# The opening of a two-block transformer kernel in another order: input, its norm and the first modulation panels

## The diff under test

The input is split over the two load queues and goes ahead of the panels: its first half is the second load on SyncE's queue, its second half the first on ScalarE's. The first weight panel goes behind the constants, and the second one waits until modulation panel 7 has landed. TensorE turns the input before it does any modulation panel, and does the norm's first transposes before panel 7. VectorE does the four tiles of the norm after panels 0 and 2, and panels 4, 5, 6 after them. ScalarE keeps the four tiles before it splits weight panel 0. Panels 2 to 4 of the modulation get a place in the memory that `hlo` takes later, since `y` is now written by the norm while they are in use.

```diff
     hhi = sb("hhi", [KD, TT], F32R)
+    with ExitStack() as s:
+        early_mods = sb("early_mods", [3, PANEL], F32, s)
     hlo = sb("hlo", [KD, TT], F32R)
...
-    FIRST_MODS = [mraw[:, 0, :], mraw[:, 1, :]] + [y_whole[:, PANEL * n:PANEL * (n + 1)] for n in range(3)] + [mod5[:, :], mraw[:, 0, :], mraw[:, 1, :]]
+    FIRST_MODS = [mraw[:, 0, :], mraw[:, 1, :]] + [early_mods[:, n, :] for n in range(3)] + [mod5[:, :], mraw[:, 0, :], mraw[:, 1, :]]
...
         sp.dma_start(par[:, :], io["par"][:, 0:NPAR]).then_inc(*up("par_in", "all", 16))
+        sp.dma_start(xin[:, 0:4, :], io["xT"].rearrange("(k p) t -> p k t", p=P)[:, 0:4, :]).then_inc(*up("xT_in", by=16))
+        sp.dma_start(cst[:, :], io["cst"]).then_inc(*up("cst_in", "all", 16))
         sp.dma_start(raw[:, 0, :], io["panels"][0]).then_inc(raw_loaded[0], 16)
-        sp.dma_start(cst[:, :], io["cst"]).then_inc(*up("cst_in", "all", 16))
-        sp.dma_start(xin[:, :, :], io["xT"].rearrange("(k p) t -> p k t", p=P)).then_inc(*up("xT_in", "all", 16))
         for k in range(6, 8):
             sp.wait_ge(*at(("first_added0", "first_read1")[k - 6], "all"))
             sp.dma_start(FIRST_MODS[k], io["mod_panels"][k]).then_inc(*up(f"first_mod{k}", "in", 16))
+        sp.wait_ge(*at("first_mod7", "in"))
         sp.dma_start(raw[:, 1, :], io["panels"][1]).then_inc(raw_loaded[1], 16)
...
+        act.dma_start(xin[:, 4:8, :], io["xT"].rearrange("(k p) t -> p k t", p=P)[:, 4:8, :]).then_inc(*up("xT_in", "all", 16))
         for k in range(6):
             act.dma_start(FIRST_MODS[k], io["mod_panels"][k]).then_inc(*up(f"first_mod{k}", "in", 16))
...
         for t in TILES(L):
             b = 2 * (t % 2)
-            if t == 0:
-                split(0)
             act.wait_ge(*at("x_in", t))
             act.activation(x[:, t, :], ps[:, b:b + 2, :].rearrange("p a n -> p (a n)"), ACT.Copy).then_inc(*up("x_kept", t))
             C.name("x_new", ("n0", t), *C.labels[("x_kept", t)])
+        split(0)
...
-        for k in (0, 2, 4, 5, 6):
+        first_mod(0)
+        first_mod(2)
+        norm_stats("n0")
+        for k in (4, 5, 6):
             first_mod(k)
-        dve.wait_ge(*at("first_added2", "all"))
-        dve.wait_ge(*at("first_read3", "all"))
-        dve.wait_ge(*at("first_added4", "all"))
-        norm_stats("n0")
...
-        first_mod(1)
-        first_mod(3)
-        pe.wait_ge(*at("ones", "all"))
-        for k in (0, 2, 4):
-            first_sum(k)
         pe.wait_ge(*at("cst_in", "all"))
         pe.wait_ge(*at("xT_in", "all"))
         for t in TILES(L):
             ...
             ins.then_inc(*up("x_in", t))
+        first_mod(1)
+        first_mod(3)
+        pe.wait_ge(*at("ones", "all"))
+        for k in (0, 2):
+            first_sum(k)
+        norm("n0")
         first_mod(7)
-        first_sum(5)
+        for k in (4, 5):
+            first_sum(k)
         first_sum(6).then_inc(mod_used, 8)
-        norm("n0")
```

## What the kernel has to compute

```python
def rmsnorm(x, g):
    xf = x.astype(jnp.float32)
    y = xf * lax.rsqrt(jnp.mean(xf * xf, axis=-1, keepdims=True) + EPS)
    return (y * g.astype(jnp.float32)).astype(x.dtype)

def modulate(h, shift, scale):
    return h * (1 + scale[:, None, :]) + shift[:, None, :]

def sandwich(x, fn, g_pre, g_post, shift, scale, gate, res_w):
    h = modulate(rmsnorm(x, g_pre), shift, scale)
    y = rmsnorm(fn(h), g_post)
    return x + res_w * gate[:, None, :] * y

def first_block(x, c, w_ada, b_ada, ...):
    c_act = jax.nn.silu(c)
    for l in range(DEPTH):
        mod = (c_act @ w_ada[l] + b_ada[l]).reshape(b, N_SUB, 3, D_MODEL)
        ffn1 = lambda h: swiglu(h, ffn1_w_gu[l], ffn1_w_down[l])
        ...
        x = sandwich(x, ffn1, norm_pre[l, 0], norm_post[l, 0], mod[:, 0, 0], mod[:, 0, 1], mod[:, 0, 2], 0.5)
        ...
    return x
```

## Where the time went without the edit

| what | us or share |
| --- | --- |
| median of 3 runs | 3996.68 (3994.33 to 3997.38) |
| TensorE busy | 3796.5 us, 95% |
| VectorE, ScalarE, GpSimd busy | 54%, 34%, 37% |
| DMA share of the stretches 0 to 10, 10 to 20, 20 to 30, 30 to 40 us | 0.82, 1.02, 1.03, 0.70 |
| TensorE busy in 30 to 40, 40 to 50, 50 to 60 us | 9.26, 6.13, 10.00 us |
| granted clock in the same three stretches (1.00 is 2.4 GHz) | 0.91, 0.50, 0.90 |
| `xT` (2 MB), from issue to landing | 25.8 us |
| panels 6 and 7 of the modulation on SyncE's queue, from issue to landing | 17.1 us (median) |
| scaling one tile of the norm on VectorE | 0.16 and 0.75 us |

### Its profile

One profiled execution on the slowest core, in us unless ns is written; L12 is line 12 of the kernel. 1 busy time (PEld: TensorE's weight loads), 2 busy tenths in 40 slices (PEclk: granted clock), 3 DMA queues, 4 the chain that ended last, 5 costly groups with the idle time before them and its releaser, 6 DMA issues.

```text
span 3994.4 us, 50578 instructions
## 1 busy us (share of the span) xinstructions
PE 3796.5 (95%) x19252; PEld 3168.7 (79%) x19252; DVE 2154.3 (54%) x2983; ACT 1371.4 (34%) x1831; POOL 1483.0 (37%) x1012
## 2 busy tenths in 40 slices
PE   8999897999998999999999989999899999999999
PEld 7888685877886878888888778888687888777887
DVE  5555746126776371367732267777636368524334
ACT  3222644243223252272232342222325272334223
POOL 2555341435664302203433224444230305553443
PEclk9999999999998999999999999999899999999999
DMA  5555221224442101101121123333120202222222
GB/s 211 180 192 185 85 85 43 96 84 158 158 158 95 60 11 47 54 1 53 64 74 65 62 90 123 125 122 125 57 70 15 86 1 95 95 96 83 95 95 84
DMA packets 57658, 367.41 MB, mean 92 GB/s; under 512 B 5792, under 2 KB 12192, under 8 KB 14112
## 3 DMA queue, kind: packets, MB, share of 16 engines
q1 hardware_dynamic: 42064, 271.11, 19.9%
q10 hardware_dynamic: 15440, 94.12, 6.4%
HBM read 363.11 MB, written 2.10 MB: 91 GB/s over the span
## 4 chain that ended last, share of the span: by engine, by line
issue 61%; POOL 29%; PE 9%; POOLq 0%; DVE 0%; ACT 0%; DVEq 0%; ACTq 0%
POOL b_wlo L623 29%; PE ps L1838 3%; PE ps L1840 3%; PE ps L1839 3%; POOLq L637 0%; DVE b_y L1304 0%; POOLq L639 0%; DVE b_x L1308 0%; DVE b_y L1361 0%; PE ps L1914 0%; ACT b_whi L664 0%; PE ps L1901 0%; ACT b_xout L730 0%; DVE b_small L1306 0%; POOLq L623 0%
## 5 line engine op out<-in xcount | busy, mean ns | idle before, releaser
L623 POOL TENSOR_TENSOR b_wlo<-b_raw,b_whi 128x512 fp32r<-128x512 f32 x1008 | 1482.8, 1502 | 2490.9 <-ACT b_whi L664 2490.9
L1838 PE MATMUL ps<-b_hhi,b_whi 128*128 128x512 f32 x3032 | 1119.7, 369 | 22.1 <-POOL b_wlo L623 12.9
L1839 PE MATMUL ps<-b_hlo,b_whi 128*128 128x512 f32 x3032 | 1111.1, 366 | 0.0
L1840 PE MATMUL ps<-b_hhi,b_wlo 128*128 128x512 f32 x3032 | 1110.0, 366 | 0.0
L664 ACT ACTIVATE b_whi<-b_raw 128x2048 fp32r<-128x2048 f32 x252 | 481.5, 1911 | 896.4 <-PE ps L1840 872.0
L1838 PEld LDWEIGHTS ps<-b_hhi,b_whi 128*128 128x128 f32 x3032 | 574.5, 189 | 127.3 <-issue 23.0
L1839 PEld LDWEIGHTS ps<-b_hlo,b_whi 128*128 128x128 f32 x3032 | 574.7, 190 | 93.2 <-issue 1.4
L1840 PEld LDWEIGHTS ps<-b_hhi,b_wlo 128*128 128x128 f32 x3032 | 574.2, 189 | 93.7
L1361 DVE TENSOR_TENSOR b_y<-ps,b_y 128x512 f32<-128x512 f32 x496 | 335.5, 689 | 239.7 <-PE ps L1840 239.5
L1838 PE MATMUL ps<-b_whi,b_dhi 128*128 128x512 f32 x992 | 392.9, 396 | 0.1
L1839 PE MATMUL ps<-b_wlo,b_dhi 128*128 128x512 f32 x992 | 392.3, 396 | 0.0
(11 more groups left out here) (308 smaller groups left out, 4769.3 us busy)
## 6 DMA issues: line engine op xcount, KB each, us to landing
b_raw<-panels SPq DMA_DIRECT2D x252, 1024.0 KB, 4.8
b_mraw<-mod_panels ACTq DMA_DIRECT2D x78, 1024.0 KB, 5.0
b_y<-mod_panels ACTq DMA_DIRECT2D x3, 1024.0 KB, 16.3
b_xin<-xT SPq DMA_DIRECT2D x1, 2048.0 KB, 25.8
b_mraw<-mod_panels SPq DMA_DIRECT2D x2, 1024.0 KB, 17.1
b_crow<-par ACTq DMA_DIRECT2D x2, 1024.0 KB, 5.0
b_rope<-rope ACTq DMA_DIRECT2D x4, 512.0 KB, 3.6
outT<-b_xout SPq DMA_DIRECT2D x4, 512.0 KB, 3.6
```

Source lines behind the costliest of these rows:

```text
L623: ins = pool.tensor_tensor(wlo[:, s, c], raw[:, s, c], whi[:, s, c].bitcast(F32), ALU.subtract)
L1838: pe.matmul(out, a[0], b[0], start=first, stop=False)
L1839: pe.matmul(out, a[0], b[1], start=False, stop=False)
L1840: return pe.matmul(out, a[1], b[0], start=False, stop=last)
```

## Forecast, written ahead of the run

The opening was taken to bound the kernel, with VectorE becoming its path: first modulated tile at about 42 us, 1.5 us earlier, plus 1 to 2 us behind it, together about 3 us of 3997; predicted 3994 us, 3988 to 4000.

## Timing with the edit

Change in run time: +0.20%.

The changed kernel takes 4005.34 us (median of 17 runs, 4000.54 to 4008.06) against 3997.38 us before (17 runs, 3991.96 to 3999.44) on the same chips. The ratio is 1.0020, with a 95% interval of 1.0013 to 1.0027: slower by 8 us, where 3 us less had been forecast. The profiled execution took 4007.35 us, with a span of 4005.5 us.

The account below looks back on a forecast made before the run.

Parts of the forecast that it names:

- Bounded by the opening, one to one: Whole kernel: only the first 60 us change, and what they win or lose reaches the end about one to one.
- Panels 0 and 2: VectorE's opening: panel 0 lands about 11.5 us, done 15.5; panel 2 lands not before about 19, ends near 25, slowed by GpSimd.
- four tiles of the norm, 3.7 us, to about 29: VectorE after panel 2, which ends near 25 us: the norm's four tiles take 3.7 us, ending at about 29.
- Panels 4, 5, 6, 12 us: VectorE after the norm: these three modulation panels take 12 us, ending at 41 us.
- sum and scale: Opening, after panels 4, 5, 6 end at 41 us: done at about 42, when the first modulated tile comes.
- What lay behind the tile: After the first modulated tile: GpSimd's second low part no longer runs beside VectorE's low parts, worth 1 to 2 us.
- The rival: Opening: panel 2 at 22 us or later, VectorE ends at 46, TensorE at 0.50 clock; about 4002 us; slower given 0.05.

Follow-up runs that it names:

- the input really first: Changed kernel with the constants loaded first and ScalarE's queue issuing no modulation panel until both input halves had landed; 4000.58 us, ratio to before 1.0001 to 1.0019.

## Review

### Why the prediction was wrong

Forecast were 3994 us (3988 to 4000) and the first modulated tile, ScalarE's first write of the modulated input, at about 42 us (43.53 before). The kernel took 4005.34 us, and the tile came at 54.40.

**Bounded by the opening, one to one: right.** TensorE's first low-part products came 8.53 us later (68.20 against 59.67 us), the kernel 8.0 us later. In six variants the products started 5.0 to 17.2 us later than before, and the medians rose by 1.8 to 16.0 us in about the same order. Behind the start of these products the eight profiled executions took 3927.8 to 3937.3 us, with 3934.7 before and 3937.3 changed, so a difference of a few us between two variants need not come from the opening.

**Panels 0 and 2: the first right, the second too cautious.** Panel 0 was expected at 11.5 us and came at 11.27. Panel 2 was expected not before 19 and done at 25; it came at 17.63 and was done at 21.6, with GpSimd not yet at work.

**The step that failed: "four tiles of the norm, 3.7 us, to about 29".** It let the norm follow panel 2 without a wait and priced the landing of the input nowhere: since the input stood in front of panel 0, which was expected at 11.5 us, it was taken to be there by then. I took the place in the queue for the order of landing. The input's half on SyncE's queue, third in order of issue, took 16.5 us to land; the constants behind it, which hold the identity that turns the input, landed at 20.9 us. The reciprocal of the first tile started at 32.40 us after 10.77 us of idle VectorE, and the norm ended at 37.5: 8.5 us behind the forecast (10.8 for the wait and 1.1 for slower tiles, less 3.4 that panel 2 was early).

**The main cause of the 8 us** is this late input, in an order in which both engines have to wait for it. VectorE idled 10.77 us with the norm ahead of its panels 4, 5 and 6; TensorE began at 20.95 us with the turning, where before it had begun at 12.18 us with a panel. Three runs show it, with the engines' order as changed and the loads moved:

| turning of the input starts | VectorE idle before the norm | first modulated tile | median us |
| --- | --- | --- | --- |
| 28.16 (loads as before the change) | 20.30 | 61.70 | 4012.25 |
| 20.95 (the change) | 10.77 | 54.40 | 4005.34 |
| 10.55 (panels held until the input had landed) | none | 49.37 | 4000.58 |

From 20.95 to 28.16 the tile follows one to one. In the last row it follows only by half, since VectorE's own work binds, and holding the panels makes panel 0 start at 16.49 instead of 11.27 us. Late panels do not explain the table: in the first row panel 0 starts at 7.41 us and the tile is the latest, in the last at 16.49 and the tile is the earliest.

The late input is not all of the 10.87 us. With the input really first the tile is still 5.8 us later than before; there panels 2 and 6 of VectorE ran beside GpSimd and took 7.38 and 7.14 us instead of 3.61 each. Part of the 10.77 us is the way from the turning to the norm: 11.45 us from its start to the first reciprocal, 9.47 before, since the change puts ScalarE's split of weight panel 0 (1.91 us, from 27.81) in between; no run moved that split alone. And the loads alone, with the engines in the order of before, already put the tile off by 6.7 us (to 50.21): VectorE's panel 4, behind which TensorE turns the input in that order, came 4.1 us later and took 7.34 us instead of 3.61 beside GpSimd, whose weight panel landed at 25.30 instead of 11.67 us.

The order has a share of its own: with the norm behind the panels on both engines, and all else as changed, the tile came at 50.71 us and the kernel took 3997.97 us. With VectorE's order alone put back it came at 58.45 us, because TensorE's queue still held a landed panel and three sums behind the norm.

**Why the input lands late: two queues with rows of unlike length.** The DMA share was 1.02 from 10 to 20 us, so no rate was lost; it went to the panels. Most of the 3219 packets of the first 70 us lie in two classes: 1408 (1680 less 272) from 2 KB to under 8 KB, and 1539 (3219 less 1680) of 8 KB or more. The input's rows are 512 fp32 numbers, 2 KB, the panels' 2048 numbers, 8 KB. After the first half of the input had landed, at about 8 us, ScalarE's queue brought three panels, 3 MB, by 17.63 us, while SyncE's queue was still bringing the one MB of the other half (to about 17.7). With the panels held back the same half took 8.7 us instead of 16.5. With the identity moved in front of the half, the half took 18.7 us, and the turning began only 0.45 us earlier.

It is not that ScalarE's queue goes first whatever it carries. In the kernel before, both queues carried panels of 8 KB rows for a while, and there they were even:

```profile
6.71 0.22 ACT L794 ACTIVATE b_csil<-b_par 128x24 f32<-128x24 f32 x1 [0.93 <-DMA b_par<-par]
7.41 0.35 DVE L1261 TENSOR_SCALAR b_macc<-b_mraw,b_csil 128x256 f32<-128x256 f32 x1 [6.39 <-DMA b_mraw<-mod_panels]
...
11.67 1.91 ACT L664 ACTIVATE b_whi<-b_raw 128x2048 fp32r<-128x2048 f32 x1 [4.73 <-DMA b_raw<-panels]
...
12.18 6.96 PE L1871 MATMUL ps<-b_csil,b_mraw 128*128 128x1 f32 x32 [12.18 <-DMA b_mraw<-mod_panels]
```

SyncE's weight panel landed 5.0 us after the parameters in front of it in the queue, ScalarE's panel 1 landed 4.8 us after panel 0. The parameters themselves (293 KB in rows of 2.3 KB) took 5.9 us beside ScalarE's panels, and 3.5 in the changed kernel, beside the other half of the input. No run changes the length of the rows alone.

The Trainium skill, page "DMA: Bandwidth & Descriptors", section "Queues, rings and completion order", states that a DMA engine goes round its queues packet by packet. With the packets of 2 and 8 KB of the trace, that rule gives the input, by an estimate, a fifth of the rate. The trace agrees roughly: the 256 KB of constants, in 2 KB rows too, landed some 3.2 us after the half, and at 415 GB/s the queues together move 1.3 MB in that time.

**"Panels 4, 5, 6, 12 us": 15.5 us.** They ran from 37.39 to 52.88 us. The second weight panel, held until panel 7 had landed, put GpSimd's low part at 43.33 to 49.1, beside panels 5 and 6: panel 5's seven chained operations took 6.28 us instead of 3.61. I had counted this collision for panel 2, where it did not occur; it hit two tiles of the norm (1.48 and 1.57 us instead of 0.75) and panel 5. The Trainium skill, page "SBUF — State Buffer", section "SBUF: two separate sides", states that GpSimd and VectorE share one pair of ports as an exclusive lock. In the trace GpSimd stops at 35.20 us, and the next tile takes 0.75 us again, which agrees; the ports themselves no run shows.

The sum closes: 8.5 us for the norm, 3.5 for the panels and about 0.5 for sum and scale make the 12.4 us between the tile expected at 42 and the 54.40 measured.

**What lay behind the tile: right in direction, in part for another reason.** Forecast was a gain of 1 to 2 us there, because GpSimd would no longer run beside VectorE's low parts. The low parts of the modulated input took 0.69 us without GpSimd beside them (1.75 for the first one before), and from the tile to the low-part products it took 13.80 us instead of 16.14: 2.3 us gained. Of these, 1.0 us lies before TensorE's first product of the tile (2.32 us behind the tile, 3.36 before), where the low parts bind. The rest goes with TensorE's clock: in the six kernels that have no GpSimd work beside the tile, the way to the low-part products took 13.78 to 15.33 us, the longer the later after the first product they went from 0.63 to 0.40 us each.

**The rival**, the way that had been named for ending slower, had the direction and nearly the time (4002 us), but by another way: panel 2 was to land at 22 us or later, VectorE to end at 46 and TensorE to run its first products at half clock. Panel 2 landed at 17.63, and VectorE ended at 52.9. Its clock was right in part: TensorE was granted 0.50 from 30 to 50 us, and panel 7 took 6.83 us there against 3.70 before (panel 1 took 4.84 against 6.96). In the changed kernel this was hidden: TensorE still waited 1.91 us for VectorE's panel 6.

**Open:** the loads alone, with the order of before, and the changed kernel with the norm behind the panels start the low-part products at the same time (65.41 and 65.47 us), and their medians are 4003.49 and 3997.97 us. The intervals of the two overlap (1.0007 to 1.0025, 0.9999 to 1.0017); the runs of each spread by 8 to 10 us. The profiled executions of these two took 3937.2 and 3933.9 us behind that point; what makes this part differ stays open.

### What to carry to other kernels

Being first in a queue is not being first to land: here 1 MB in 2 KB rows took 16.5 us beside another queue's 8 KB rows, and 8.7 us with that queue held. So hold the other queue until the urgent load is in, and count what the held loads lose (5.2 us for panel 0 here); giving both loads rows of one length is another way, which no run tried. Before work is moved ahead in an in-order queue, write down when its input will be there; if that is later than the work it overtakes, the wait can be paid in full (here a turning 7.2 us later made the tile 7.3 us later), and moving it on one engine alone can hand the wait to another engine. A panel loaded later also moves the GpSimd work that it feeds, so look which VectorE work that now falls on. None of the six variants was faster than the kernel before: its order let the panels fill the time in which the input was on its way.

### What was not expected of the hardware

The share of two DMA queues by the length of their rows: 7.2 and 16.5 us for two halves of one input, and 8.7 us for the slower one with the other queue held; with 8 KB rows on both queues, 5.0 and 4.8 us for a panel each.

TensorE's clock was granted at 0.50 from 30 to 50 us while it was busy for the whole 20 us, all but 2.8 us of it with products of one column each (32 of them in 6.8 to 7.0 us). It rose again after the products of 512 columns had begun: 0.52 from 50 to 60 us, 1.00 from 60 to 70. A busy TensorE is not one at full clock. The same 32 products took 6.96 us at 12 us in the kernel before, too, where the granted clock reads 1.00; what held them there no run shows.
